# Four-layer hybrid backbone on eight cores: next layer's weights and w_out loaded ahead, first projections ahead of the last transposes

### What does this kernel compute?

```python
for i in range(DEPTH):                         # DEPTH = 4
    h = x * (1 + scale) + shift                # from the conditioning vector
    if i % 2 == 0:
        q, k, v, g = split(h @ gla_w_in[j])
        low = einsum('bld,zdr->zblr', h, dec_w1)          # two low-rank gates
        log_a = log_sigmoid(einsum('zblr,zrk->zblk', low, dec_w2) + dec_b) / 16
        o = gla_bidir(rope(q), rope(k), v, log_a)
        y = (rms_norm(o) * silu(g)) @ w_out[i]
    else:
        q, k, v, g = split(h @ na_w_in[j])                # 16 heads of 64
        y = (neighbourhood_softmax(q, k, v, bias) * silu(g)) @ w_out[i]
    x = layer_norm(ALPHA * x + gate * y)
```

### What does the change do?

Five things are changed at the joints of layers and stages.

1. w_out of an NA layer goes into three places that are free earlier: half of the bias tables, two rows of `V` and one of `Wp`. GpSimd issues these three loads in the last head pair, ahead of its second product.
2. The first weights of the next layer are issued ahead of the output projection (`gla_first`, `na_start`). Head pairs of even number now use the upper half of `Wp`. The gate weights of GLA (`weights_g`) stay behind the output projection, as do rope, the bias tables and the second head pair's weights.
3. TensorE does the first four k blocks (NA) or low blocks (GLA) of the next layer ahead of the last pair's transposes (`early`), in the banks of the output projection.
4. The eviction of the last pair's transposes is split, four of its eight parts on VectorE.
5. The low blocks' evictions are split, one direction on each of ScalarE and VectorE, and the gates wait for their own block alone.

```diff
-    wout_n = arena[:, 0:KC * D].rearrange("p (k c) -> p k c", k=KC)
+    wout_n = [(arena[:, a:a + n * D].rearrange("p (k c) -> p k c", k=n), k0, n) for a, k0, n in ((tab0, 0, 5), (v0, 5, 2), (4 * D, 7, 1))]
...
+    wslot = lambda p: 4 * ((p + 1) % 2)
+
+    def na_first(l):
+
+
+        nb = len(blocks)
+        early = [(("k", 0, b), b) for b in range(nb - 1)]
+        late = [(("q", 0, b), b) for b in range(0 if need(l) else 1, nb - 1)]
+        late += [(("k", 0, nb - 1), 4), (("q", 0, nb - 1), 5)] + [(("v", 0, b), 4 + (b + 2) % 4) for b in range(nb)]
+        return early, late
...
+        def last_hT(l):
+
+            pe.wait_ge(a_hT, l, NQ - 1, 0)
+            pe.wait_ge(v_hT, l, NQ - 1)
+
+        def early(l):
+
+            if l % 2 == 0:
+                pe.wait_ge(d_w1, l)
+                pe.wait_ge(g_w1, l)
+            units = [(u, n) for n, u in enumerate(gla_units(l)[0]["low"][:-1])] if l % 2 == 0 else na_first(l)[0]
+            for b, (u, n) in enumerate(units):
+                pe.wait_ge(a_hT, l - 1, 2 * b, 1)
+                pe.wait_ge(v_y, l - 1, NT - 2 + n // 2, n % 2)
+                if l % 2 == 0:
+                    gla_unit(l, u, ps[n])
+                else:
+                    na_unit(l, u, ps[n])
...
-            pe.wait_ge(a_hT, l - 1, NQ - 1, 1)
             pe.wait_ge(v_id, 0)
-            first = na_units(l, 0)
-            for u, unit in enumerate(first):
-                if u >= 4:
-                    na_unit_free(l, first[u - 4])
-                na_unit(l, unit, ps[4 + u % 4])
-            for unit in first[-4:]:
-                na_unit_free(l, unit)
+            used = {n: unit for unit, n in na_first(l)[0]}
+            for unit, n in na_first(l)[1]:
+                if n == 4:
+                    last_hT(l - 1)
+                na_unit_free(l, used.get(n))
+                na_unit(l, unit, ps[n])
+                used[n] = unit
...
             if need(l):
+                early(l + 1)
                 pair(l, NQ - 1)
...
-                for z in range(2):
-                    act.wait_ge(p_low, l, b)
-                    e.activation(out=lowT[z * 32:z * 32 + 16, a:a + n], in_=ps[bank["low", b, 0, 0]][z * 32:z * 32 + 16, 0:n],
-                                 func=AF.Copy).then_inc(*a_low(l, b, z))
+                if l and b == len(blocks) - 1:
+                    to_hT(l - 1, NQ - 1)
+                act.wait_ge(p_low, l, b)
+                e.activation(out=lowT[0:16, a:a + n], in_=ps[bank["low", b, 0, 0]][0:16, 0:n], func=AF.Copy).then_inc(*a_low(l, b))
...
-            for k in range(4 if l < 0 else 8):
+            for k in range(4 if l < 0 or q == NQ - 1 else 8):
...
+        def gla_first(l):
+
+
             if l:
-                pool.wait_ge(p_y, l - 1, NT - 1, 1)
+                pool.wait_ge(p_prj, l - 1, "g", NP - 1, len(na_groups(l - 1)) - 1)
+                pool.wait_ge(p_s, l - 1, NP * len(na_tiles(l - 1)) - 1, 1)
...
+            weights(l, 0)
+            weights_v(l, 0)
+
+        def gla(l):
+            if l:
+                pool.wait_ge(p_y, l - 1, NT - 1, 1)
+            else:
+                gla_first(l)
+            weights_g(l, 0)
...
+        def na_start(l):
+
+            pool.wait_ge(p_g, l - 1, NS - 1, len(pairs_of(NS - 1)) - 1)
+            pool.wait_ge(p_lg, l - 1, NS - 1, 0)
+            for i in (1, 0, 3, 2):
+                na_weights(l, i, 0)
...
             pool.wait_ge(p_y, l - 1, NT - 1, 1)
-            for i in (1, 0, 3, 2):
-                weights(i, 0)
+            for i in (1, 0, 3):
+                na_weights(l, i, 1)
             stored(l - 1)
...
+                    if g == 1 and p == NP - 1:
+                        pool.wait_ge(v_m, l, p * T - 1, 1)
+                        pool.wait_ge(p_pv, l, p * T - 1, 1)
+                        pool.wait_ge(p_prj, l, "g", p - 1, G - 1)
+                        for w, k, n in wout_n:
+                            e.dma_start(out=w, in_=w_out[l].rearrange("(k p) c -> p k c", p=128)[:, k:k + n, :]).then_inc(*d_wo(l, by=16))
                     product(p, g)
-            for half in range(2):
-                pool.wait_ge(p_prj, l, "g", NP - 2 + half, G - 1)
-                e.dma_start(out=wout_n[:, 4 * half:4 * half + 4, :],
-                            in_=w_out[l].rearrange("(k p) c -> p k c", p=128)[:, 4 * half:4 * half + 4, :]).then_inc(*(d_wo, d_wo2)[half](l, by=16))
...
         def outproj(l):
+            if need(l):
+                if l % 2:
+                    gla_first(l + 1)
+                else:
+                    na_start(l + 1)
```

More of the change, by code:

```diff
@@ L569, in gla_unit @@
                 z = 1 if back(s) else 0
-                pe.wait_ge(a_low, l, len(blocks) - 1, 1)
+                pe.wait_ge(a_low, l, group(s))
+                pe.wait_ge(v_low, l, group(s))
                 pe.wait_ge(d_w2, l)
@@ L627, in gla_unit @@
                 ins.then_inc(*p_ut(l, s))
+        def last_hT(l):
[13 more added lines that the diff above has]
+                    na_unit(l, u, ps[n])
         def gla(l):
             its, bank, before, last_units = gla_units(l)
-            pe.wait_ge(d_w1, l)
-            pe.wait_ge(g_w1, l)
-            if l:
-                pe.wait_ge(a_hT, l - 1, NQ - 1, 1)
-            else:
-                pe.wait_ge(v_hT, l - 1, NQ - 1)
-                pe.wait_ge(a_hT, l - 1, NQ - 1, 0)
             pe.wait_ge(v_id, 0)
             if l:
+                last_hT(l - 1)
                 pe.wait_ge(v_y, l - 1, NT - 1, 1)
-            for i in ["low"] + list(range(-2, NS + 2)):
+                gla_unit(l, its["low"][-1], ps[bank[its["low"][-1]]])
+            else:
+                pe.wait_ge(d_w1, l)
+                pe.wait_ge(g_w1, l)
+                last_hT(l - 1)
+            for i in ([] if l else ["low"]) + list(range(-2, NS + 2)):
                 for u in its[i]:
@@ L656, in na_unit @@
                 for k in range(KC):
-                    ins = e.matmul(ps_u[:, 0:n], lhsT=Wp[:, 4 * (p % 2) + w, k, :], rhs=hT[:, k, a:a + n], start=k == 0, stop=k == KC - 1)
+                    ins = e.matmul(ps_u[:, 0:n], lhsT=Wp[:, wslot(p) + w, k, :], rhs=hT[:, k, a:a + n], start=k == 0, stop=k == KC - 1)
                 ins.then_inc(*p_prj(l, kind, p, b))
@@ L764, in outproj @@
         def outproj(l):
-            wout = wout_g if l % 2 == 0 else [wout_n[:, k, :] for k in range(KC)]
+            wout = wout_g if l % 2 == 0 else [w[:, k, :] for w, _, n in wout_n for k in range(n)]
             pe.wait_ge(d_wo, l)
@@ L1089, in gla @@
             its, bank, before, last_units = gla_units(l)
+            dve.wait_ge(g_low, l)
+            for b, (a, n) in enumerate(blocks):
+                if l and b == len(blocks) - 1:
+                    to_hT(l - 1, NQ - 1)
+                dve.wait_ge(p_low, l, b)
+                e.tensor_copy(out=lowT[32:48, a:a + n], in_=ps[bank["low", b, 0, 0]][32:48, 0:n]).then_inc(*v_low(l, b))
             if l:
@@ L1247, in na @@
             dve.wait_ge(p_y, l - 1, NT - 1, 1)
-            for u, unit in enumerate(na_units(l, 0)):
-                na_unit(l, unit, ps[4 + u % 4])
+            for unit, b in na_first(l)[0]:
+                na_unit(l, unit, ps[b])
+            to_hT(l - 1, NQ - 1)
+            for unit, b in na_first(l)[1]:
+                na_unit(l, unit, ps[b])
             stored(l - 1)
```

78 lines of the change are left out of this document (37 added, 41 removed).

### Where does the old version spend its time?

One profiled execution on the slowest core, in us unless ns is written; L12 is line 12 of the kernel. 1 busy time (PEld: TensorE's weight loads), 2 busy tenths in 40 slices (PEclk: granted clock), 3 DMA queues, 4 the chain that ended last, 5 costly groups with the idle time before them and its releaser, 6 DMA issues.

```text
span 2882.9 us, 64385 instructions; the slowest of 8 cores (2842.6 to 2882.9 us)
## 1 busy us (share of the span) xinstructions
PE 2207.3 (77%) x21328; PEld 1570.0 (54%) x21328; DVE 1751.5 (61%) x3864; ACT 1554.9 (54%) x3302; POOL 1182.8 (41%) x943
## 2 busy tenths in 40 slices
PE   3767787777688888897575777778776998898764
PEld 2545665644466665666343555656544666666631
DVE  0445545568267766677491455555783777777757
ACT  0545666756255555565363466667562565665622
POOL 1135555669222222210294455556691222222039
PEclk9988988989789999997797888888988999999777
DMA  9443332244575666543465422323346666555344
GB/s 226 143 88 74 67 74 67 64 118 164 105 120 92 113 95 111 107 80 56 111 185 117 98 68 67 82 59 80 112 161 116 115 88 87 87 87 87 54 124 169
DMA packets 442372, 296.70 MB, mean 103 GB/s; under 512 B 329216, under 2 KB 395072, under 8 KB 442048
## 3 DMA queue, kind: packets, MB, share of 16 engines
q1 hardware_dynamic: 328352, 247.78, 35.1%
q0 software_dynamic: 108672, 37.96, 12.1%
q10 hardware_dynamic: 5024, 6.85, 0.8%
HBM read 219.32 MB, written 36.70 MB: 89 GB/s over the span
## 4 chain that ended last, share of the span: by engine, by line
PE 39%; POOL 16%; issue 14%; DMA 13%; DVE 11%; ACT 6%; DVEq 1%; SPq 0%; POOLq 0%; ACTq 0%
PE psum L665 8%; PE psum L657 6%; POOL arena L1520 6%; DMA arena<-arena 5%; PE psum L559 4%; PE psum L751 4%; PE psum L579 3%; DVE t L1267 3%; POOL arena L1522 3%; PE psum L724 2%; POOL xt L1392 2%; PE psum L737 2%; DVE t L1262 2%; POOL arena L1443 2%; DVE arena L1194 2%
## 5 line engine op out<-in xcount | busy, mean ns | idle before, releaser
L983 ACT ACTIVATE arena<-t,nm 128x832 bf16<-128x832 f32 (+1 forms) x544 | 512.6, 942 | 389.6 <-DVE nm L1262 190.6
L1480 POOL TENSOR_TENSOR arena<-arena 128x512 bf16<-128x512 f32 (+1 forms) x72 | 86.8, 1205 | 1001.9 <-DVE arena L1239 987.2
L1262 DVE CUSTOM_DVE_ANT_0 t<-psum,arena 128x832 f32<-128x832 f32 x416 | 391.1, 975 | 84.2 <-PE psum L724 78.0
L657 PE MATMUL psum<-hT,arena 128*128 128x512 bf16 (+1 forms) x1216 | 279.6, 379 | 40.5 <-DMA arena<-na_w_in 38.0
L665 PE MATMUL psum<-arena,hT 128*128 128x128 bf16 x4480 | 304.8, 232 | 2.1 <-ACT UT L941 1.9
L779 PE MATMUL psum<-arena,UT 128*128 128x512 bf16 x1120 | 260.1, 392 | 57.4 <-DMA arena<-w_out 38.0
L665 PEld LDWEIGHTS psum<-arena,hT 128*128 128x128 bf16 x4480 | 281.0, 105 | 18.6 <-issue 11.9
L566 PE MATMUL psum<-arena,hT 128*128 128x256 bf16 x2304 | 270.2, 274 | 1.6 <-DMA arena<-gla_w_in 1.4
L751 PE MATMUL psum<-arena 128*128 128x64 bf16 (+1 forms) x3520 | 223.4, 202 | 46.8 <-DMA arena<-arena 46.8
L566 PEld LDWEIGHTS psum<-arena,hT 128*128 128x128 bf16 x2304 | 226.4, 98 | 29.0 <-issue 2.0
L1520 POOL TENSOR_TENSOR arena<-arena,lnb 128x1024 f32<-128x1024 f32 x70 | 196.4, 2805 | 95.3 <-ACT arena L1020 95.2
(11 more groups left out here) (135 smaller groups left out, 4261.9 us busy)
## 6 DMA issues: line engine op xcount, KB each, us to landing
adaW<-ada_w SPq DMA_DIRECT2D x42, 1024.0 KB, 6.1
xs<-arena SPq DMA_DIRECT2D x54, 512.0 KB, 2.9
arena<-natab SPq DMA_DIRECT2D x32, 640.0 KB, 6.0
xt<-xs SPq DMA_DIRECT2D x35, 512.0 KB, 4.3
lnb<-rope SPq DMA_DIRECT2D x32, 512.0 KB, 5.6
xt<-xt SPq DMA_DIRECT2D x128, 128.0 KB, 2.4
arena<-na_w_in POOLq DMA_DIRECT2D x64, 256.0 KB, 6.1
arena<-xin SPq DMA_DIRECT2D x18, 512.0 KB, 7.0
```

The source lines that it names most:

```text
L657: ins = e.matmul(ps_u[:, 0:n], lhsT=Wp[:, 4 * (p % 2) + w, k, :], rhs=hT[:, k, a:a + n], start=k == 0, stop=k == KC - 1)
L983: e.activation(out=E[:, 2 * hp + (n + 1) % 2, 0:cols], in_=Sx[:, hp, 0:cols], func=AF.Exp, scale=-1.0, bias=nm[:, (n + 1) % T, hp:hp + 1], ...
L1262: e.tensor_tensor_reduce(out=Sx[:, hp, c0:c0 + m], in0=S[hp][:, c0:c0 + m], in1=tab[:, 2 * (p % 2) + hp, tc:tc + m], scale=1.0, scalar=3.0 ...
```

### What were the times without the change?

| | |
|---|---|
| runs | 2873.41, 2877.88, 2878.93 us |
| profiled execution | 2884.43 us; its span on the slowest core 2882.9 us |
| TensorE busy | 2207.3 us (77%) |
| VectorE, ScalarE, GpSimd busy | 1751.5, 1554.9, 1182.8 us |
| chain that ended last | PE 39%, POOL 16%, issue 14%, DMA 13%, DVE 11%, ACT 6% |

### Did it help?

The edit saved 3.2% of the run time.

The changed kernel takes 0.968 of the time before (95% interval 0.9636 to 0.9716). Its profiled execution took 2787.53 us, span 2786.0, against 2884.43 and 2882.9: 96.9 us less, where the sum of the prediction said 110.6. In a later comparison it came to 0.970 (0.9687 to 0.9716). The ratio rests on the two of its five runs at a granted clock of 0.90 (2779.65 and 2787.53 us); in the other three (2831.03 to 2834.72) four cores were at 0.83 to 0.85.

What follows compares the result with a forecast made beforehand. TensorE and GpSimd bound the kernel, except five lone loads at joints, 90.5 us. Terms: 29.4 + 28.9 + 20.8 + 15.7 + 27.8 - 12 = 110.6; 2884.4 less 110.6, less 6.55, gives 2767 us; range 2746 to 2798.

Steps and rivals of the forecast that it cites:

- J1: Joint of layer 0 to 1: from last transposes to first scores 49.7 us become 20.3, gain 29.4.
- J4: Joint of layer 2 to 3: from last transposes to first scores 48.3 us become 19.5, gain 28.9.
- Rival C: Early blocks run at TensorE's lower clock: 4.1 us lost at J1 and J4, 4.5 at J3; time 2780, chance 0.10.
- E: Loads don't come early, as a wait in GpSimd's order holds them to the old place: 2878 us, chance 0.02.
- J2: Layer 1's mixer into its output projection, which starts at 1390.7 instead of 1411.5 us: gain 20.8.
- J5: Layer 3's mixer into its output projection: the 16.25 us wait less 0.60 for an eviction, gain 15.7.
- a little over one full delay of 5.4: Last head pair at J2 and J5: w_out's load delays transposes by 6 us at each, 12 together.
- Rival A: Every transpose beside w_out is late, 3.0 us each: 31 us, not 12; time 2786, chance 0.18.
- D: Transposes fall behind for good after w_out's issue, costing 130 us: slower, 2885 us, chance 0.03.
- J3: Joint of layer 1 to 2: 39.5 us become 7.6, gross gain 31.9; rope 4.1 late, net 27.8.
- Rival B: Joints wait for unmoved loads: rope 9.4 us more, second pair's weights 7 at J1 and J4; time 2790, chance 0.10.
- The next wait at J1 and J4: Bias tables start no later, costing nothing; second pair's weights also nothing, with a bound of some 7 us.

Runs made afterwards that it cites:

- Late loads: Changed kernel with early blocks back behind the last transposes and the next layer's first weights requested as before: 0.994 of the time before (0.991 to 0.997).
- late blocks: Changed kernel with the early projection blocks put back behind the last transposes, loads still early: 0.974 of the time before (0.970 to 0.978).
- Late w_out: Changed kernel with w_out of layers 1 and 3 in its new places but asked for behind the last product: 0.978 of the time before (0.972 to 0.984).

### Why the prediction held, and where it fell short

**J1, J4 (29.4 and 28.9).** Right to 0.1 us on the profiled core: 49.7 to 20.3, and 48.3 to 19.5. Late loads and late blocks confirm the two steps apart: 17.5 to 19.7 us of load and 7.6 to 9.2 of blocks and clock. The clock term, 1.94 for 3.60, is seen in both directions. Rival C, early blocks at the lower of the two levels, is out: 32 matmuls took 7.12 us with the gaps between evictions. So is E: the loads come early.

**The average core gained less** than the profiled one at these joints: 27.2 and 25.4. Before the change the eight cores' J1 ran from 43.6 to 50.2, with the landing of the load. The core that ended last, which is the one profiled, had the longest J4 (48.3) and J3 (52.5) of the eight, and the longest wait at J2. After the change all eight took 20.3 at J1. The sum of such gains is right from slowest core to slowest core only if the same core has the longest wait at every joint.

**J2, J5 (20.8 and 15.7, less 12).** The waits were priced right on the core that was read: there the output projection came 20.96 and 15.85 us after UT's last eviction, and comes 0.14 after it now. On the mean of the eight cores it was 17.5 and 15.4. Late w_out agrees within 2 us: it lost 14.0 and 5.9, which with the load's price of 7.2 and 9.9 makes 21.2 and 15.8, where its own waits were 19.2 and 14.4 on the mean. The price was some 17 us, not 12 (17.1 by the stages, 17.0 as idle time on the profiled core, 15.9 on the mean): the mis-sized term is "a little over one full delay of 5.4", and it was one delay of 10.3 and 8.6 over the usual 3.0.

Rival A was right in that not only one transpose is late: both that were issued beside the load were, at either joint. But its sum, each late by its own landing, 31 us, is out, and so is D: they land within 1 us of each other, when the load ends, and TensorE waits for both at once (8.59 and then 1.51 us of idle time at J2, 6.90 alone at J5). The Trainium skill, "DMA: Bandwidth & Descriptors", section on queues, rings and completion order, has each engine take turns between the queues with work. The trace agrees in that each transpose issued beside w_out's loads was late, by 6.5 to 10.3 us; it does not follow that the delays add up.

**J3 (31.9 gross, 4.1 lost).** This step fell short: 21.5 us gained on the profiled cores, 17.9 on the mean, against 27.8. Of the 9.9 on the mean 6.1 are only that the core read before had the longest J3 (52.5, mean 46.4). The rest is mostly what was mis-sized, rope's landing.

The prediction took 10 us, down from 19.4, since three of the four loads beside it were gone; it took 14.49. That 19.4 was itself the longest of the eight cores: before the change the same load took 9.3 to 19.4 us, mean 11.9, with all four loads beside it, and with the change 10.7 to 14.6, mean 12.1. Taking three loads away did not shorten it.

What held it up were SP's own broadcasts, which the prediction does not count, and the gate weights, the one load that it leaves beside rope: with the broadcasts behind it rope took 8.9 us on the mean, with the gate weights behind it too 5.7, about the 5.9 that would have been in time. The swap, which the prediction does not have either, came 1.1 us after rope. J3 fell by 3.7 and then 2.0 us with these two moves. Rival B's first half came to 4.5 of its 9.4 us; its second half, the second pair's weights, did not come: TensorE's idle time for na_w_in is gone from the page.

**The next wait at J1 and J4** was set to nothing for the tables and was 2.7 us on the profiled core at J4, in mixer 3 (means 0.5 and 0.9).

**The sum.** On the profiled cores the five terms come to 29.4 + 28.8 + 10.9 + 7.3 + 21.5 = 97.9 against 110.6: 6.3 of the 12.7 are J3, 6.3 the mixers (w_out's price and the tables). Elsewhere, layer 0 reached its last transposes 9.8 us sooner on these two cores (720.28 and 710.43; 1.7 on the mean of eight) and layer 2 took 10.0 longer (2.4 on the mean). Runs and cores differ by as much there (layer 2 took 481 to 488 on the eight cores of the changed kernel), and these I leave unexplained. That the profiled times differ by 96.9, so near to the five terms, is in part luck: these two cancel.

### What carries over to other kernels?

Load the next stage's weights into places that come free early, and put work that needs only old data into the gap ahead of a stage's last step; the rows around the gap priced both to 0.1 us on the core that they were read from. Then ask of every load that is now hidden which small transfers run beside it, and hand it out in pieces shorter than their lead: here that gave back 14.7 us of 17.1. When a joint gets shorter, look at every transfer that is still issued at it, moved or not, in the order of its queue: the next wait was a rope load and a 2.3 us copy behind a megabyte of broadcasts that nobody needed yet. And read a landing on all cores before building on it: the one that J3 was sized from was the longest of eight.

### What had not been expected of the hardware

A copy within SBUF that lands in 2.4 us in the median took 13.3 us with some 2 MB of loads issued in the 5 us ahead of it (two of 512 KB, one of 128, rope's 512 and the gate weights), 7.7 with rope and the gate weights ahead and the broadcasts 2.4 us behind it, and 8.6 when the second copy met the gate weights and the next rope load. And the clock of the last transposes is not settled by work ahead of them alone: in the version with w_out in pieces core 1's at J4 took 3.50 us, behind 6.22 us of projections and 3.51 us of idle time, at a granted clock of 0.50 (window 2085 to 2087):

```profile
2074.98 6.22 PE L692 MATMUL psum<-hT,arena 128*128 128x256 bf16 x32
2084.71 3.50 PE L520 MATMUL psum<-cstb,arena 128*128 128x128 f32 x16 [3.51 <-ACT arena L1055]
```

In the changed kernel they took 1.94, behind 1.86 us of idle time. The difference of 1.6 us is that of J4 on seven cores, 21.1 instead of 19.5. The two go together in the nine profiles that keep the early blocks at a mean granted clock near 0.90: at J4 the transposes took 1.94 us on the 50 cores with 1.8 to 1.9 us of idle time ahead of them, and 3.4 to 3.5 on the 22 with 3.5.
